# Seven products in place of eight in the up projection of two feed-forwards

## The edit

The first four hidden blocks of a feed-forward (two pairs) are computed as before. From the third pair on, a pair's up projection is seen as a product of 2 x 2 parts: two halves of the 1024 inputs, two row tiles, two hidden blocks. It is computed with seven products, each of four matmuls of 128 columns that accumulate, in two rounds of four and three products through the four quarters of bank 0. Their operands are sums of weight parts (`up_weights`, per pair) and sums of row parts (`row_sums`, once per feed-forward). VectorE takes the parts out of the bank after each round (`take_first`, `take_second`), adds them to the hidden values, and applies the ReLU and the square in one operation in place of ScalarE. ScalarE's loop runs for the first four blocks alone. The new buffers lie in the arena; one new semaphore per feed-forward counts what was taken.

```diff
+PLAIN_STEPS = 4
...
+        HSUM = at7(4, 4, P)
+        UP2, UP3, UP4 = at7(P), at7(P), at7(P)
+        UP = at7(2, T)
...
+        at7 = Places(NSA_KEPT_AT)
+        USUM = at7(2, 4, 512)
...
+                def winograd_up(p, second):
+
+                    q = p - PLAIN_STEPS // 2
+                    w = [[mlp_buffer(2 * p + i)[:, k * 512:(k + 1) * 512] for k in range(2)] for i in range(2)]
+                    x = [[HT[:, 4 * k:4 * k + 4, tt * P:(tt + 1) * P] for tt in range(TT)] for k in range(2)]
+                    u = USUM[:, q % 2]
+                    if second:
+                        pe.wait_ge(S["up_taken"], 7 * q + 3)
+                        pairs = ((u[:, 0, :], HSUM[:, 0]), (u[:, 3, :], x[1][1]), (w[1][1], HSUM[:, 3]))
+                    else:
+                        pe.wait_ge(S["up_weights"], 4 * q + 8)
+                        if q:
+                            pe.wait_ge(S["up_taken"], 7 * q)
+                        else:
+                            pe.wait_ge(S["hidden_act"], PLAIN_STEPS)
+                        for i in range(2):
+                            pe.wait_ge(mlp_loaded(2 * p + i), 16 * ((2 * p + i) // MLP_RING + 1))
+                        pairs = ((w[0][0], x[0][0]), (w[0][1], x[1][0]), (u[:, 1, :], HSUM[:, 1]), (u[:, 2, :], HSUM[:, 2]))
+                    for n, (left, right) in enumerate(pairs):
+                        for k in range(4):
+                            last = mm(bank[0][:, n * P:(n + 1) * P], left[:, k * P:(k + 1) * P], right[:, k, :], start=k == 0, stop=k == 3)
+                    last.then_inc(S["up_round"], 1)
...
                     for n in range(7) if p < MLP_PAIRS - 1 else MLP_LAST_ORDER:
                         if n == 1:
                             pe.wait_ge(S["combined"], 8 * (p + 1))
-                        if n == 4 and p + 1 < MLP_PAIRS:
-                            up(2 * p + 3)
+                        if n == 4 and p == 0:
+                            up(3)
+                        if n == 4 and 0 < p < MLP_PAIRS - 1:
+                            winograd_up(p + 1, True)
                         last = mm(product_bank(n)[:], *pairs[n], start=p == 0, stop=p == MLP_PAIRS - 1)
...
                 first_ups()
                 for p in range(MLP_PAIRS):
                     if 0 < p < MLP_PAIRS - 1:
-                        up(2 * p + 2)
+                        winograd_up(p + 1, False)
                     products(p)
...
-                for i in range(STEPS_MLP):
+                for i in range(PLAIN_STEPS):
                     act.wait_ge(S["hidden_ready"], i + 1)
                     if i >= 2:
                         act.wait_ge(S["hidden_gated"], i - 1)
...
             def stream_dve():
 
-                for p in range(MLP_PAIRS):
-                    i, j = 2 * p, 2 * p + 1
-                    b = [mlp_buffer(n)[:, D + c * 512:D + (c + 1) * 512] for n in (i, j) for c in range(2)]
-                    a = [act_c[:, n % 4, tt * P:(tt + 1) * P] for tt in range(TT) for n in (i, j)]
-                    asum, wsum = ASUM[:, p % 2], WSUM[:, p % 2]
+                def weight_sums(p):
+
+                    wsum = WSUM[:, p % 2]
+                    b = [mlp_buffer(n)[:, D + c * 512:D + (c + 1) * 512] for n in (2 * p, 2 * p + 1) for c in range(2)]
                     if p >= 2:
                         dve.wait_ge(S["pair_used"], p - 1)
-                    for n in (i, j):
+                    for n in (2 * p, 2 * p + 1):
                         dve.wait_ge(mlp_loaded(n), 16 * (n // MLP_RING + 1))
                     V.tensor_tensor(wsum[:, 0, :], b[1], b[0], ALU.subtract).then_inc(S["combined"], 1)
                     V.tensor_tensor(wsum[:, 2, :], b[3], b[1], ALU.subtract).then_inc(S["combined"], 1)
@@ -2236,10 +2269,11 @@
                     V.tensor_tensor(wsum[:, 1, :], b[3], wsum[:, 0, :], ALU.subtract).then_inc(S["combined"], 1)
                     dve.wait_ge(S["combined"], 8 * p + 3)
                     V.tensor_tensor(wsum[:, 3, :], b[2], wsum[:, 1, :], ALU.subtract).then_inc(S["combined"], 1)
-                    for n in (i, j):
-                        dve.wait_ge(S["hidden_act"], n + 1)
-                        g = act_g[:, n % 2, :]
-                        V.tensor_tensor(act_c[:, n % 4, :], g, g, ALU.mult).then_inc(S["hidden_gated"], 1)
+
+                def act_sums(p):
+
+                    asum = ASUM[:, p % 2]
+                    a = [act_c[:, n % 4, tt * P:(tt + 1) * P] for tt in range(TT) for n in (2 * p, 2 * p + 1)]
                     dve.wait_ge(S["hidden_gated"], 2 * p + 2)
                     V.tensor_tensor(asum[:, 0, :], a[2], a[3], ALU.add).then_inc(S["combined"], 1)
                     V.tensor_tensor(asum[:, 2, :], a[0], a[2], ALU.subtract).then_inc(S["combined"], 1)
@@ -2247,8 +2281,79 @@
                     V.tensor_tensor(asum[:, 1, :], asum[:, 0, :], a[0], ALU.subtract).then_inc(S["combined"], 1)
                     dve.wait_ge(S["combined"], 8 * p + 7)
                     V.tensor_tensor(asum[:, 3, :], a[1], asum[:, 1, :], ALU.subtract).then_inc(S["combined"], 1)
+
+                def row_sums():
+
+                    x = [[HT[:, 4 * k:4 * k + 4, tt * P:(tt + 1) * P] for tt in range(TT)] for k in range(2)]
+                    V.tensor_tensor(HSUM[:, 0], x[0][1], x[0][0], ALU.subtract).then_inc(S["up_weights"], 1)
+                    V.tensor_tensor(HSUM[:, 2], x[1][1], x[0][1], ALU.subtract).then_inc(S["up_weights"], 1)
+                    dve.wait_ge(S["up_weights"], 1)
+                    V.tensor_tensor(HSUM[:, 1], x[1][1], HSUM[:, 0], ALU.subtract).then_inc(S["up_weights"], 1)
+                    dve.wait_ge(S["up_weights"], 3)
+                    V.tensor_tensor(HSUM[:, 3], HSUM[:, 1], x[1][0], ALU.subtract).then_inc(S["up_weights"], 1)
+
+                def up_weights(p):
+
+                    q = p - PLAIN_STEPS // 2
+                    u = USUM[:, q % 2]
+                    w = [[mlp_buffer(2 * p + i)[:, k * 512:(k + 1) * 512] for k in range(2)] for i in range(2)]
+                    for n in (2 * p, 2 * p + 1):
+                        dve.wait_ge(mlp_loaded(n), 16 * (n // MLP_RING + 1))
+                    V.tensor_tensor(u[:, 0, :], w[1][0], w[1][1], ALU.add).then_inc(S["up_weights"], 1)
+                    V.tensor_tensor(u[:, 2, :], w[0][0], w[1][0], ALU.subtract).then_inc(S["up_weights"], 1)
+                    dve.wait_ge(S["up_weights"], 4 * q + 5)
+                    V.tensor_tensor(u[:, 1, :], u[:, 0, :], w[0][0], ALU.subtract).then_inc(S["up_weights"], 1)
+                    dve.wait_ge(S["up_weights"], 4 * q + 7)
+                    V.tensor_tensor(u[:, 3, :], w[0][1], u[:, 1, :], ALU.subtract).then_inc(S["up_weights"], 1)
+
+                part = [bank[0][:, n * P:(n + 1) * P] for n in range(4)]
+
+                def take_first(p):
+
+                    q = p - PLAIN_STEPS // 2
+                    dve.wait_ge(S["up_round"], 2 * q + 1)
+                    V.tensor_copy(UP4, part[0]).then_inc(S["up_taken"], 1)
+                    dve.wait_ge(S["up_taken"], 7 * q + 1)
+                    V.tensor_tensor(UP2, UP4, part[2], ALU.add).then_inc(S["up_taken"], 1)
+                    V.tensor_tensor(UP[:, 0, 0:P], UP4, part[1], ALU.add)
+                    dve.wait_ge(S["up_taken"], 7 * q + 2)
+                    V.tensor_tensor(UP3, UP2, part[3], ALU.add).then_inc(S["up_taken"], 1)
+
+                def take_second(p):
+
+                    q = p - PLAIN_STEPS // 2
+                    dve.wait_ge(S["up_round"], 2 * q + 2)
+                    dve.wait_ge(S["up_taken"], 7 * q + 3)
+                    V.tensor_tensor(UP4, UP2, part[0], ALU.add).then_inc(S["up_taken"], 1)
+                    V.tensor_tensor(UP[:, 1, P:T], UP3, part[0], ALU.add).then_inc(S["up_taken"], 1)
+                    V.tensor_tensor(UP[:, 1, 0:P], UP3, part[2], ALU.subtract).then_inc(S["up_taken"], 1)
+                    dve.wait_ge(S["up_taken"], 7 * q + 4)
+                    V.tensor_tensor(UP[:, 0, P:T], UP4, part[1], ALU.add).then_inc(S["up_taken"], 1)
+
+                dve.wait_ge(S["norm_hidden"], 8)
+                for p in range(MLP_PAIRS):
+                    if 2 * p < PLAIN_STEPS:
+                        weight_sums(p)
+                        for n in (2 * p, 2 * p + 1):
+                            dve.wait_ge(S["hidden_act"], n + 1)
+                            g = act_g[:, n % 2, :]
+                            V.tensor_tensor(act_c[:, n % 4, :], g, g, ALU.mult).then_inc(S["hidden_gated"], 1)
+                    else:
+                        take_first(p)
+                        weight_sums(p)
+                        take_second(p)
+                        dve.wait_ge(S["up_taken"], 7 * (p - PLAIN_STEPS // 2) + 7)
+                        for n in range(2):
+                            V.scalar_tensor_tensor(act_c[:, (2 * p + n) % 4, :], UP[:, n, :], 0.0, UP[:, n, :], ALU.max, ALU.mult).then_inc(
```

(16 more changed lines are left out.)

## The program it belongs to

```python
def _sq_relu_mlp(h, w_up, w_down):
    u = jax.nn.relu(h @ w_up)
    return (u * u) @ w_down

def second_block(x, ...):
    for i in range(DEPTH):
...
        h = _rmsnorm(x, norm_ffn[i])
        x = x + _sq_relu_mlp(h, mlp_w_up[i], mlp_w_down[i])
    return _rmsnorm(x, norm_final)
```

## Baseline

| | before |
|---|---|
| median of 3 runs | 2377.78 us |
| lowest to highest | 2370.82 to 2380.6 us |
| profiled execution | 2374.57 us |
| its span in the profile | 2372.7 us |
| PE (TensorE matmul) busy | 2304.7 us, 97% |
| PEld (TensorE weight load) busy | 1949.5 us, 82% |
| DVE (VectorE) busy | 1377.7 us, 58% |
| ACT (ScalarE) busy | 548.0 us, 23% |
| granted TensorE clock, mean | 0.995 of full speed |

### Its profile

One profiled execution on the slowest core, in us unless ns is written; L12 is line 12 of the kernel. 1 busy time (PEld: TensorE's weight loads), 2 busy tenths in 40 slices (PEclk: granted clock), 3 DMA queues, 4 the chain that ended last, 5 costly groups with the idle time before them and its releaser, 6 DMA issues.

```text
span 2372.7 us, 36494 instructions
## 1 busy us (share of the span) xinstructions
PE 2304.7 (97%) x14626; PEld 1949.5 (82%) x14626; DVE 1377.7 (58%) x2948; ACT 548.0 (23%) x1769; POOL 334.0 (14%) x390
## 2 busy tenths in 40 slices
PE   8999999999999999999999989999999999999998
PEld 7558999998999884599999989989866668776665
DVE  5845898994444478468889844444663332464334
ACT  2121225541101122322255301011310001451001
POOL 0000124441111200011244311111000000000000
PEclk9999999999999999999999999999999999999999
DMA  6313899999999942159999999999435433304341
GB/s 237 107 71 142 342 380 419 417 411 422 421 415 421 422 166 106 36 194 364 389 418 417 412 421 421 412 421 376 174 147 208 164 120 122 128 36 168 152 177 54
DMA packets 88326, 642.34 MB, mean 271 GB/s; under 512 B 11947, under 2 KB 14546, under 8 KB 15710
## 3 DMA queue, kind: packets, MB, share of 16 engines
q1 hardware_dynamic: 55676, 420.85, 44.8%
q0 software_dynamic: 31488, 218.34, 22.4%
q10 hardware_dynamic: 994, 0.82, 0.1%
HBM read 638.69 MB, written 1.06 MB: 270 GB/s over the span
## 4 chain that ended last, share of the span: by engine, by line
PE 85%; DMA 11%; DVE 2%; ACT 1%; issue 1%; SPq 0%; DVEq 0%; PEldq 0%
PE bank L960 22%; PE bank L982 14%; DMA weight_ring<-in_experts 11%; PE bank L644 8%; PE bank L678 8%; PE bank L601 5%; PE bank L566 4%; PE bank L971 3%; PE bank L615 2%; PE bank L879 2%; PE bank L631 2%; PE bank L520 2%; PE bank L1172 1%; PE bank L590 1%; PE bank L660 1%; PE bank L1216 1%
## 5 line engine op out<-in xcount | busy, mean ns | idle before, releaser
L982 PE MATMUL bank<-arena,weight_ring 128*128 128x152 f32 x4096 | 546.1, 294 | 31.8 <-DMA weight_ring<-in_experts 31.8
L982 PEld LDWEIGHTS bank<-arena,weight_ring 128*128 128x128 f32 x4096 | 531.8, 190 | 48.0 <-DMA weight_ring<-in_experts 28.1
L960 PE MATMUL bank<-hidden_T,weight_ring 128*128 128x152 f32 x4096 | 544.5, 293 | 0.0
L960 PEld LDWEIGHTS bank<-hidden_T,weight_ring 128*128 128x128 f32 x4096 | 533.1, 190 | 0.9
L2021 DVE CUSTOM_DVE_ANT_0 arena<-arena 128x1024 f32<-128x1024 f32 x208 | 258.3, 1242 | 335.6 <-DMA arena<-in_expert_rows,choice_by_pair 334.8
L1297 POOL DMA_INDIRECT arena<-in_expert_rows,choice_by_pair x208 | 216.8, 1043 | 832.6 <-DVE arena L2034 502.2
L2034 DVE SCALAR_TENSOR_TENSOR arena<-arena,pair_weights 128x1024 f32<-128x1024 f32 x202 | 260.2, 1288 | 14.5 <-ACT pair_weights L1494 14.0
L1492 ACT ACTIVATE pair_weights<-pair_dots 128x1 f32<-128x1 f32 x208 | 41.7, 200 | 526.8 <-DVE pair_dots L2021 526.7
L678 PE MATMUL bank<-arena 128*128 128x512 f32 x352 | 161.5, 592 | 0.0
L2242 DVE TENSOR_TENSOR arena<-arena 128x256 f32<-128x256 f32 x64 | 27.2, 425 | 226.4 <-ACT arena L1560 226.4
L601 PE MATMUL bank<-hidden_T,weight_ring 128*128 128x256 f32 (+1 forms) x576 | 131.6, 386 | 3.3 <-DMA weight_ring<-in_dense_h 3.0
(11 more groups left out here) (377 smaller groups left out, 2714.8 us busy)
## 6 DMA issues: line engine op xcount, KB each, us to landing
weight_ring<-in_experts SPq DMA_DIRECT2D x256, 1024.0 KB, 10.3
weight_ring<-in_dense_h SPq DMA_DIRECT2D x22, 2048.0 KB, 8.3
weight_ring<-in_mlp SPq DMA_DIRECT2D x32, 1024.0 KB, 6.8
arena<-in_mlp SPq DMA_DIRECT2D x32, 1024.0 KB, 6.8
weight_ring<-in_dense_nsa SPq DMA_DIRECT2D x9, 2048.0 KB, 7.8
weight_ring<-in_dense_rg SPq DMA_DIRECT2D x7, 2048.0 KB, 7.7
arena<-in_expert_rows,choice_by_pair POOLq DMA_INDIRECT x208, 11.2
arena<-distance_bias_scratch SPq DMA_DIRECT2D x2, 768.0 KB, 5.5
```

The source lines that it names most:

```text
L960: last = mm(bank[s % 3][:, 0:DT_TOK], w[:, k * P:(k + 1) * P], HT[:, k, 0:DT_TOK], start=k == 0, stop=k == KD - 1)
L982: last = mm(bank[4 + k // 2][:, (k % 2) * DT_TOK:(k % 2 + 1) * DT_TOK], w[:, k * P:(k + 1) * P], HACT[:, s, :], start=s == 0 and k % 2 == ...
```

## A guess before measuring

It took a chain of VectorE's operations and TensorE's first round to bound the changed pairs: about 12.2 us against 6.89, 5.3 us more per pair, some 148 us over 28 pairs, giving 2525 us, range 2485 to 2560 us.

## On the chip

Slower: a run takes 4.2% more time than it did.

The changed kernel takes 2475.49 us (median of 4 runs, 2470.85 to 2479.16) against 2377.55 us before. The ratio is 1.0415, 95% interval 1.0387 to 1.0443, so it is slower by 98 us. The profiled execution of it took 2475.22 us, with a span of 2473.4 us; the mean granted TensorE clock is 0.980 in place of 0.995.

The account below looks back on a forecast made before the run.

Parts of the forecast that it names:

- the length of a pair: Second feed-forward stream, before the change: one pair of hidden blocks takes TensorE 6.89 us, about 3.5 of it 16 up matmuls.
- The chain: VectorE's operations between TensorE's first rounds: 5.5 + 3.5 + 0.9 = 9.9 us per pair, which the 1.9 us first round cannot overlap.
- the cycle: One changed pair: VectorE's 9.9 us, about 0.4 for semaphores and the 1.9 us first round, about 12.2 us against 6.89.
- TensorE's wait: In the changed pairs of both feed-forward streams, TensorE waits roughly half of that stretch.
- The clock: If TensorE's granted clock fell from 1.00, the first round's 1.9 us would double and the time go towards 2570 us.
- TensorE's gain: Up matmuls per pair, 28 of 128 columns replacing 16 of 256: 3.3 us against about 3.5, some 0.2 us less.
- The other side: TensorE's remaining products cover all VectorE sums: 6 us less, 2372 us; chances 0.02 faster by over 0.5%, 0.03 within 0.5%.

## Looking back

### Why the prediction was wrong

The forecast was 2525 us (2485 to 2560), slower by 148 us; measured were 2475.5 us, slower by 98. The direction and the place were right: the order that the change gives VectorE puts sums of weights into the path between two rounds of TensorE. The size was not, because the length of a pair was misread and its path put together wrongly.

**The cause.** TensorE now waits 2.77 us per pair for the last of four weight sums that VectorE forms after everything else, and after most of these waits its granted clock falls, so that the first round of the next pair (16 matmuls, 32 records in the trace) takes 5.3 us in place of 3.7. Moving these four sums in front of the taking of the second round, with nothing else changed, took the kernel from 2475.5 to 2359.7 us, 0.7% below the kernel before.

**The sum.** With the sums moved a pair takes 12.26 us against 12.91 before, so TensorE's own work fell by 0.65 us: over the 28 changed pairs 28 x 0.65 = 18 us gained. Each of 26 waits adds 15.30 - 12.26 = 3.04 us (2.77 us of idle and the restart): 79 us lost. The fall of the clock adds 16.93 - 15.30 = 1.63 us, 24 times: 39 us lost. Together 79 + 39 - 18 = 100 us, against 101 us between the two spans and 98 between the medians.

**The step that failed first: the length of a pair.** The prediction took 6.89 us, the distance between two groups of 16 up matmuls on TensorE's timeline, for a pair. It is half of one: two such groups, one for each hidden block, make a pair. A float32 matmul of the program is two records in the trace, so eight calls show as x16, and a pair takes 12.91 us. For the same reason the first round was priced at 16 x 0.119 = 1.9 us, where 32 records take 3.67 us at full clock. The instruction counts give it away: 16 pairs in each of two feed-forwards with seven products are 224 calls, and the groups of that line add up to 352 + 96 = 448 records.

**The chain, the second step that failed.** The prediction added all of VectorE's work, 9.9 us, to the first round, and called the result the cycle, 12.2 us. VectorE is busy 8.59 us per pair, since operations that don't depend on each other start 0.60 us and 0.20 us apart, closer than the 0.69 and 0.29 that one lasts. And its operations on the first round and the sums of the down weights don't lie on the path: they run while TensorE does four products and the second round, and VectorE then still waits 2.57 us. The path of a pair is the first round, 5.30 us, these four products and the second round, 6.12 us, and VectorE's work from there to the last weight sum, 5.51 us, together 16.93 us. TensorE's wait, put at roughly half of a cycle, is 2.77 us of it. So the cycle was put at 12.2 us (measured 16.93) on top of a pair of 6.89 (measured 12.91), and the increase at 5.3 us where it was 4.0. Both lengths came out too short, by 4.7 and 6.0 us; that their difference is only a third too large is luck.

**The clock.** The prediction didn't count it: it named a fall of the clock only as a case towards 2570 us, above its own range. It is two fifths of the loss: with three matmuls whose result is overwritten filling the wait, and VectorE's chain as it was, the first round went back to 3.68 us at a clock of 1.00 and the kernel to 2439.9 us. That the transfers of weights land in the same stretch is not the reason, for the DMA engines' busy share was 1.01 in rounds at full speed and 0.73 in a slow one.

**TensorE's gain.** It was put at about 0.2 us per pair, from a rate of 0.119 us for 128 columns and a halved pair; it is 0.65. Up matmuls of 128 columns in place of 256, with eight products kept, cost 11 us in all (2387.2 us), so the narrow shape takes back only a part of what the eighth product saves.

**The other side.** The prediction's way to a time that isn't slower, TensorE's remaining products covering VectorE's sums, needs room for 8.59 us of VectorE in 12.26 us of TensorE. It is there: four more sums per pair, added to the kernel with the moved sums, left its time at 2359.3 us. Only the order decides whether it is used.

### What to carry to other kernels

Before pricing a cycle, check the count of records in the trace against the calls in the program: a call can be more than one instruction. When work moves to an engine with slack, its total says little; write down where each operation stands in that engine's order, what waits for it, and what the engine itself waits for at that point, and put the operations for the next step into the latter. A short wait of TensorE can cost more than its length, since its clock may fall behind it, as here by 1.63 us behind 2.77.

### What the hardware showed that was not expected

The granted clock fell between its two levels (1.2 and 2.4 GHz) after idle stretches of a few microseconds inside a stream in which TensorE is otherwise busy all the time: after waits of 2.77 us 24 times of 26, after 2.17 us 13 times of the 24 whose round can be read from the distance to the next one, after 1.57 us never. The fall can come after the wait, inside the round behind it: in the round that began at 1876.98 us of the changed kernel's span the clock was 1.00 for the first 0.92 us and 0.50 by 1.52 us. Where it fell, the round had a mean clock of 0.68 to 0.69 and took 1.54 to 1.63 us longer. What divides the two outcomes after equal waits these runs don't tell, but the falls have an order: in the changed kernel the first 16 records of six rounds in a row took 3.14, 3.01, 2.88, 2.76, 2.64 and 2.51 us, so the fall came a little later in each, and behind the seventh wait it didn't come.

The Trainium skill, page TensorE: Matmul & The Clock Gate, section "HAM oscillation — how this bites in real kernels", describes this pattern for a wait of about 3 to 5 us for a transfer behind every tile of the contraction, with a slow start at every tile. The trace agrees in the pattern (24 falls, 24 x 1.63 us = 39 us) and differs in two points, for waits of 2.77 and 2.17 us were enough, and not every wait was followed by a fall; here the measurement decides.
